# A hybrid attention, SSD and PEER layer on eight cores: the table of constants made on the chip, the bias rows spread inside SBUF

## The diff under test

GpSimd writes three iotas, and VectorE makes the table from them by memsets, comparisons and two reductions, ahead of its wait for the small tables. The upload of the table and its semaphore go; TensorE waits for `consts_ready`. Two of the old columns (`TRI`, `EYE_OWN`) become views of others. GpSimd spreads each bias row with a transfer that reads it from its SBUF partition, and the write to memory and the wait for it go.

```diff
-IDENT, FLIP, CUM, EYE, TRI, EYE_OWN, FUTURE, PAIR, IOTA = 0, 128, 256, 640, 672, 704, 736, 768, 832
-CONSTS = 848
+IDENT, FLIP, CUM, EYE, FUTURE, PAIR, IOTA = 0, 128, 256, 640, 672, 704, 768
+CONSTS = 784
+LAST = P - TO
+TRI, EYE_OWN = CUM + 2 * P + LAST, IDENT + LAST
...
-def constants():
...
         @block.sync
...
-            sp.dma_start(consts[:, :], consts_in).then_inc(consts_landed, 16)
             sp.dma_start(wdt[:, :, :], w_dt).then_inc(wdt_landed, 16)
...
         @block.gpsimd
         def _(pool):
 
+            pool.iota(ident, [[1, P]], base=0, channel_multiplier=-1, allow_small_or_imprecise_dtypes=True) \
+                .then_inc(offsets_ready, 1)
+            pool.iota(const(FLIP), [[-TO, J], [1, TO]], base=1 - TO, channel_multiplier=1,
+                      allow_small_or_imprecise_dtypes=True).then_inc(offsets_ready, 1)
+            pool.iota(const(IOTA, TOP), [[1, TOP]], base=0, channel_multiplier=0, allow_small_or_imprecise_dtypes=True) \
+                .then_inc(offsets_ready, 1)
+
             pool.wait_ge(row_staged, 1)
-            pool.dma_start(scratch_bias, bias_row[:, :]).then_inc(bias_out, 16)
-            pool.wait_ge(bias_out, 16)
             for h in range(HEADS):
-                shifted = bass.AP(tensor=scratch_bias.tensor, offset=h * ROW, ap=[[1, TO], [1, W]])
+                row = bias_row[h:h + 1, :]
+                shifted = bass.AP(tensor=row.tensor, offset=row.offset, ap=[row.ap[0], [1, TO], [1, W]])
                 rows = slice(h % J * TO, (h % J + 1) * TO)
                 pool.dma_start(bias_up[rows, h // J, :], shifted).then_inc(bias_landed, 16)
...
         @block.tensor
...
-                    pe.wait_ge(consts_landed, 16)
+                    pe.wait_ge(consts_ready, 1)
...
         @block.vector
...
             dve.memset(ones[:, :], 1.0).then_inc(ones_ready, 1)
             dve.memset(relb[BUCKETS:BUCKETS + 1, :], -BIG).then_inc(rel_ready, 1)
 
+            def make_consts():
+
+
+                old, own = slice(0, LAST), slice(LAST, P)
+                cum = lambda n, at, count: const(CUM + n * P + at, count)
+                chained(dve.memset(cum(1, 0, P)[old, :], -1.0))
+                chained(dve.memset(cum(1, 0, P)[own, :], 0.0))
+                chained(dve.memset(cum(2, LAST, TO)[old, :], 0.0))
+                chained(dve.memset(cum(2, 0, LAST)[own, :], 0.0))
+                chained(dve.memset(const(FUTURE, TO)[old, :], 0.0))
+                dve.wait_ge(offsets_ready, 3)
+                chained(dve.tensor_scalar(cum(0, 0, P), ident, 0.0, -1.0, ALU.is_lt, ALU.mult))
+                chained(dve.tensor_scalar(cum(2, 0, LAST)[old, :], ident[old, 0:LAST], 0.0, -1.0, ALU.is_lt, ALU.mult))
+                chained(dve.tensor_scalar(cum(2, LAST, TO)[own, :], ident[own, own], 0.0, None, ALU.is_ge))
+                chained(dve.tensor_scalar(const(FUTURE, TO)[own, :], ident[own, own], 0.0, -BIG, ALU.is_lt, ALU.mult))
+                chained(dve.tensor_scalar(const(FLIP), const(FLIP), 0.0, None, ALU.is_equal))
+                settle()
+                link(dve.tensor_scalar(ident, ident, 0.0, None, ALU.is_equal))
+                chained(dve.tensor_reduce(const(EYE, TO), ident.rearrange("p (j t) -> p t j", t=TO), AX_X, ALU.add))
+                settle()
+                dve.tensor_reduce(const(PAIR, TAIL), ident.rearrange("p (i n) -> p n i", n=TAIL), AX_X, ALU.add) \
+                   .then_inc(consts_ready, 1)
+                dve.wait_ge(consts_ready, 1)
+
+            make_consts()
             dve.wait_ge(smalls_landed, 16)
...
-            dve.wait_ge(consts_landed, 16)
             for a in range(HALVES):
```

More of the change, by code:

```diff
@@ L105, in bucket_selectors, with layer @@
     return (bucket[None, :] == np.arange(BUCKETS + 1)[:, None]).astype(np.float32)
-def constants():
[L110 to L129, removed]
+def layer(nc, x_t, weights, w_dt, smalls_in, key_mask, rel_bias, selectors, gains_in,
           subkeys, u_tab, v_tab, out):
-    scratch_bias = nc.dram_tensor("scratch_bias", (HEADS, ROW), F32, kind="Internal").ap()
     ctx = ExitStack()
@@ L271, in layer @@
         smalls_landed = sem("smalls_landed")
-        consts_landed = sem("consts_landed")
+        offsets_ready, consts_ready = sem("offsets_ready"), sem("consts_ready")
         wdt_landed = sem("wdt_landed")
@@ L278, in layer @@
         rows_landed = [sem(f"rows_landed{n}") for n in range(RING)]
-        bias_out = sem("bias_out")
         bias_landed = sem("bias_landed")
@@ L1628 @@
         "w_dt": dt.reshape(NC, P, SSM_HEADS).transpose(1, 0, 2),
-        "consts_in": constants(),
         "gains_in": np.concatenate([a["ffn_norm"][0].reshape(J, -1), a["final_norm"].reshape(J, -1),
@@ L1650 @@
     nc = bacc.Bacc("TRN2", target_bir_lowering=False, num_devices=CORES)
-    order = ("x_t", "weights", "w_dt", "smalls_in", "consts_in", "key_mask", "rel_bias", "selectors", "gains_in",
+    order = ("x_t", "weights", "w_dt", "smalls_in", "key_mask", "rel_bias", "selectors", "gains_in",
              "subkeys", "u_tab", "v_tab")
```

## The program it belongs to

```python
def rms_norm(x, gain):
    return x * rsqrt(mean(x * x, -1) + 1e-6) * gain

for l in range(1):
    proj = rms_norm(x, attn_norm[l]) @ w_in[l]
    q, k, v, z, xbc, dt_raw = split(proj, splits)
    # causal attention of 8 heads of 128, scores + bias_t[head, t5_bucket(t - s)]
    att = rms_norm(moba_attention(q, k, v, rel_bias), attn_out_norm[l])
    xbc = silu(causal_dwconv(xbc, conv_w[l], conv_b[l]))
    dt = softplus(dt_raw + dt_bias[l])
    # 16 heads of 64; cumulative sums of dt * a give the decays
    y = ssd(xs, dt, -exp(a_log[l]), b_ssm, c_ssm, d_skip[l]) * silu(z)
    x = x + concat([att, rms_norm_by_group(y, ssm_out_norm[l])]) @ w_out[l]
    # for each token 8 heads pick 16 of 16384 experts: rows of u_tab and v_tab
    x = x + peer_ffn(rms_norm(x, ffn_norm[l]), peer_wq[l], peer_subkeys[l], peer_u[l], peer_v[l])
out = rms_norm(x, final_norm)
```

## Where the time went without the edit

| | before |
|---|---|
| time, median of 3 | 448.56 us (446.77 to 451.6) |
| the profiled execution's own time | 443.81 us |
| span of its slowest core (core 7) | 441.9 us |
| spans of the cores | 434.9 to 441.9 us |
| busy share PE, DVE, ACT, POOL | 86%, 36%, 24%, 16% |
| DMA in the span | 140.83 MB, mean 319 GB/s |
| granted TensorE clock, core 7 | 0.922 |
| write of `scratch_bias`, 9.0 KB | 6.9 us from issue to landing |
| wait of PE for weights ahead of its first product | 3.6 us |

### Its profile

One profiled execution on the slowest core, in us unless ns is written; L12 is line 12 of the kernel. 1 busy time (PEld: TensorE's weight loads), 2 busy tenths in 40 slices (PEclk: granted clock), 3 DMA queues, 4 the chain that ended last, 5 costly groups with the idle time before them and its releaser, 6 DMA issues.

```text
span 441.9 us, 9020 instructions; the slowest of 8 cores (434.9 to 441.9 us)
## 1 busy us (share of the span) xinstructions
PE 378.9 (86%) x3884; PEld 259.4 (59%) x3884; DVE 157.2 (36%) x370; ACT 107.6 (24%) x218; POOL 70.2 (16%) x81
## 2 busy tenths in 40 slices
PE   5899999999998999946555588999899999887575
PEld 5688787777754767831222256877766666654111
DVE  1727433222544122210300755496443334332001
ACT  2202201200055210000000026785533332333000
POOL 0001200000000000000100047332134544431000
PEclk8696999999999999988687878999999999999769
DMA  7999999999999999999999889999999999999980
GB/s 194 324 332 338 324 341 341 337 340 331 344 341 331 337 346 334 336 337 346 331 351 335 311 260 306 328 338 330 325 332 333 301 336 331 334 329 336 321 294 32
DMA packets 16701, 140.83 MB, mean 319 GB/s; under 512 B 3359, under 2 KB 3913, under 8 KB 4685
## 3 DMA queue, kind: packets, MB, share of 16 engines
q1 hardware_dynamic: 6862, 82.66, 55.5%
q0 software_dynamic: 9504, 56.45, 38.7%
q10 hardware_dynamic: 296, 1.14, 0.9%
HBM read 150.90 MB, written 0.27 MB: 342 GB/s over the span
## 4 chain that ended last, share of the span: by engine, by line
PE 60%; DMA 29%; DVE 5%; issue 3%; ACT 2%; SPq 0%; DVEq 0%; POOLq 0%; ACTq 0%
PE ps L647 16%; DMA ring<-in_v_tab,swapped 9%; PE ps L979 9%; DMA ring<-in_weights 8%; DMA ring<-in_u_tab,wanted 7%; PE ps L634 6%; PE ps L991 5%; PE ps L882 3%; PE ps L1064 3%; PE ps L860 3%; DMA ring<-in_x_t 3%; DMA ring<-in_u_tab,eidx 3%; PE ps L701 2%; PE ps L903 2%; PE ps L785 1%
## 5 line engine op out<-in xcount | busy, mean ns | idle before, releaser
L647 PE MATMUL ps<-xg,ring 128*128 128x256 f32 x320 | 75.3, 395 | 5.0 <-DMA ring<-in_weights 3.6
L647 PEld LDWEIGHTS ps<-xg,ring 128*128 128x128 f32 x320 | 62.3, 197 | 17.8 <-DMA ring<-in_weights 3.8
L979 PEld LDWEIGHTS ps<-consts,ring 128*128 128x128 f32 x512 | 56.2, 143 | 25.7 <-issue 11.1
L979 PE MATMUL ps<-consts,ring 128*128 128x128 f32 x512 | 65.3, 280 | 6.7 <-DMA ring<-in_u_tab,wanted 4.4
L1064 PE MATMUL ps<-ring,vx 128*32 128x512 f32 x256 | 38.3, 672 | 8.2 <-DMA ring<-in_v_tab,swapped 7.0
L435 POOL DMA_INDIRECT ring<-in_u_tab,wanted x28 | 28.0, 998 | 41.1 <-PE ps L979 17.5
L634 PE MATMUL ps<-ring,uq 128*32 128x256 f32 x256 | 20.8, 477 | 14.7 <-DMA ring<-in_weights 13.9
L577 ACT ACTIVATE vx<-ps 128x512 f32<-128x512 f32 x44 | 24.4, 600 | 28.1 <-PE ps L979 28.0
L577 ACT ACTIVATE conv<-ps 128x512 f32<-128x512 f32 x44 | 24.7, 598 | 22.5 <-PE ps L979 22.4
L435 POOL DMA_INDIRECT ring<-in_v_tab,swapped x24 | 24.1, 1002 | 28.2 <-PE ps L979 17.0
L414 POOL IOTA rs_row<- 128x128 f32 x1 | 0.2, 242 | 167.9 <-DVE uq L1383 167.9
(11 more groups left out here) (276 smaller groups left out, 441.5 us busy)
## 6 DMA issues: line engine op xcount, KB each, us to landing
ring<-in_weights SPq DMA_DIRECT2D x37, 2048.0 KB, 29.5
ring<-in_x_t SPq DMA_DIRECT2D x4, 512.0 KB, 12.1
ring<-in_weights SPq DMA_DIRECT2D x2, 1024.0 KB, 12.0
conv<-in_subkeys ACTq DMA_DIRECT2D x1, 1024.0 KB, 14.3
ring<-in_u_tab,wanted POOLq DMA_INDIRECT x28, 29.3
consts<-in_consts_in SPq DMA_DIRECT2D x1, 424.0 KB, 15.9
ring<-in_v_tab,swapped POOLq DMA_INDIRECT x24, 34.5
hops<-scratch_bias POOLq DMA_DIRECT2D x8, 32.0 KB, 10.6
```

The source lines that it names most:

```text
L647: last = pe.matmul(ps[:, m % 2, 0:W], slab(n)[:, c * P:(c + 1) * P], xg[:, c, :], start=(c == 0), stop=(c == NC - 1))
L979: last = pe.transpose(ps[:, turn_bank(4 * at + q), i * P:(i + 1) * P], ring[:, row_slot(m), c * P:(c + 1) * P], ident)
```

## Expected

It took TensorE up to about 200 us, then the last weights' landing and gathers at the transfers' rate, as the bound; 1.3 us off that landing, most reaching the end, with no cost for table or spread, gave 447.3 us (443.5 to 450.8).

## Timing with the edit

Slower: a run takes 2.4% more time than it did.

| | before | after |
|---|---|---|
| time, median | 449.27 us (6 runs, 446.77 to 451.6) | 452.81 us (6 runs, 450.58 to 464.29) |
| ratio of the medians | | 1.0079 |
| ratio of the executions described below | | 1.0239, 95% interval 1.013 to 1.0348 |
| profiled execution, span of its slowest core | 441.9 us | 450.1 us |
| busy PE, summed | 378.9 us | 411.9 us |

The ratio of 1.0239 leaves out the executions in which one die ran slower than the other, while every count by clock further down takes all executions whose cores are on record.

What follows compares the result with a forecast made beforehand.

Steps and rivals of the forecast that it cites:

- most likely no change: Whole kernel: a time within 1% of the kernel before, given a chance of 0.82; faster by over 1% had 0.11.
- the forecast range: Whole kernel: the predicted time of 447.3 us was given a range of 443.5 to 450.8 us.
- The table is cheap and early: Kernel start: some 13 small VectorE operations, about 3 us, and three iotas fit VectorE's 5.76 us idle before its first product.
- The rival written down: Kernel start: late iotas or reductions end the table some 5 us after the window: 454 us; slower by over 1%: 0.07.
- 1.3 us off the weights: Weight transfers: dropping the table's 424 KB upload, at some 335 GB/s, brings the last weights' landing forward by 1.3 us.
- The last weights, whose landing at 237.1 us: Chain of waits after about 200 us: this landing releases the rest, and bytes removed early should bring it forward.
- Saving the round through memory is worth nothing: Bias spread: off the chain, since TensorE reaches the bias product at 90.44 us without a wait, long after the 10.6 us spreads.
- Most of the gain reaches the end, well inside the spread of the runs: Kernel end: most of the 1.3 us should arrive, since gathers follow the last weights at the transfers' rate.

## Afterwards

### Why the prediction was wrong

It forecast 447.3 us and most likely no change; the median of the measured job was 452.81 us. That is 1.0079 times the median of the kernel before; the ratio of the selected executions is 1.0239. Both kernels are compared below by pairs of cores (0 and 1, 2 and 3, and so on), which fall together; a pair is undisturbed where its lower mean clock is 0.895 or more.

**The main cause.** The change makes the executions rare in which TensorE keeps its clock. It brings the weights forward, and that takes away a wait of TensorE inside 64 products of the output projection near 205 us. In the trace of before all eight cores waited 0.3 to 5.8 us for weights there. In three traces of the changed kernel 17 of 20 cores ran them without any wait, in one burst of 8.5 to 10.5 us. In or just behind that burst pairs of cores fall to a granted clock of 0.81 and stay there for about 160 us. The pairs of cores 0 to 3 stayed undisturbed in 37 of 80 cases before and in 5 of 44 after. So the changed kernel had no execution below 441 us in 22, and the kernel before 7 in 40. A wait put back by hand, with no transfer edited, brought the undisturbed pairs to 13 of 26 (one wait of 1.9 us) and 12 of 14 (three of 1.2 us), and executions of 433.9 to 439.6 us came back, 5 in 20. On the same chip in the same job the changed kernel without the wait had 2 of 16 and the kernel before 19 of 34. If the pairs were independent draws, 2 of 16 against 13 of 26 would come by chance once in some 70 times, and against 12 of 14 once in some 13,000.

**What this does not explain: the 452.81 us itself.** It needed worse luck than one fall. All six executions of that job ended on a core whose mean clock was 0.859 or lower, three of them on core 7. In the profiled one core 7 was at 0.81 twice: from 21.1 us, long before the 64 products, to 180.4, and again from 229.4 us, inside its own 64 products, which ran late there (223.2 to 232.7 us), to 390.0. In two later jobs the changed kernel ended on a core below 0.86 in 5 of 16 executions, and its medians were 447.55 and 449.95 us, inside the forecast range, beside 448.5 and 449.28 for the kernel before. Over all jobs it is 11 of 22 for the changed kernel and 18 of 40 for the kernel before, so no run shows that the change brings these deeper cases. The two executions of the changed kernel that count in the 1.0239 had cores at mean clocks down to 0.827 themselves, so that ratio doesn't set like clock against like.

**What the level costs.** The slower of cores 0 and 1 of the kernel before took 436.1 us where undisturbed and 445.8 us where its mean clock was 0.86 to 0.895 (medians of 18 and 13 executions): some 10 us. Below 0.86 it took 456.6 us (9 executions). The trace shows how: TensorE at 0.81 frees the ring's slabs later, and the transfers of core 2 fell from 343 to 203 GB/s between 320 and 340 us. With three pauses and at 1.00 that core had 308 GB/s there. Cores 4 to 7 pay next to nothing for one such fall: core 4 was at 0.81 there too, with its transfers 0.99 busy, and ended at 436.1 us beside 435.3 before:

```profile
320.00:340.00 20.00, 19.44 (x229) 13.42 (x229) 6.63 (x12) 5.81 (x12) 7.16 (x8) 0.81 0.99 329
```

Why these have the slack and cores 0 to 3 have not was not tested.

**The table is cheap and early: right.** Some 3 us of VectorE's work were estimated, inside an idle stretch of 5.76 us. The table was done at 3.9 us and the first product on VectorE began at 7.15 us in place of 6.89, released by the small tables as before. The rival written down, that a late table would shift every product to give 454 us, came near the time by another way; no part of it happened.

**1.3 us off the weights: right in direction, too small.** The upload's bytes were priced at 1.3 us. The first transfer of 2 MB of weights had landed in full at 26.0 to 26.3 us (three traces) in place of 28.5 and 27.8 (the kernel before, with its own expert tables and with zeros in them). By the end of the projection the lead was 2.4 to 6.1 us (207.6 and 209.9 us before, against 203.8 to 205.2). One trace of each leaves room for luck: the two kernels of the old kind, alike up to there, differ by 2.3 us themselves.

**"The last weights, whose landing at 237.1 us": a misreading.** The wait in the chain that ends there is for the 33rd of 37 transfers of 2 MB. The transfers of before, in its profile (issue, first and last start; then issue to landing, shortest, median, longest):

```profile
L393 SPq DMA_DIRECT2D ring<-in_weights x37: 327/328/2762, 7.9 to 223.7; - x37
DMA to landing us min/median/max: 8.3/29.4/44.8
```

The last was issued at 223.7 us and landed at 263.3 us on that core. The forecast did not hang on it, as the transfers are at least 80% busy up to there too.

**Saving the round through memory is worth nothing: missed.** It is on no chain, as predicted. But with the spread from SBUF alone, the upload left in, the projection's last weights landed at 205.2 us, 2.4 us or more ahead. The eight spreads took 0.66 to 0.71 us of all transfer engines in place of 0.87 to 1.81, by the packets of the eight cores. The rest of its lead is not explained.

**Most of the gain reaches the end, well inside the spread of the runs: the step that failed.** The prediction carried the 1.3 us to the end by the transfers' rate, took TensorE's speed as given and had no term for what a filled wait does to its clock. At an equal clock the gain is there: the slower core of a pair took 444.6 us after and 445.8 before (cores 0 and 1 at 0.86 to 0.895), 444.6 and 446.4 (cores 2 and 3, likewise), 429.2 and 432.8 (cores 4 and 5, undisturbed), 1.2 to 3.6 us less. But the end is that of the worst of four pairs, and the step from one clock level to the other, 10 us, outweighs it. That step is what the runs showed in place of the small gain, with undisturbed pairs down from 37 of 80 to 5 of 44; how far the first job's 452.81 lies above it is the draw told above.

The Trainium skill, in "TensorE: Matmul & The Clock Gate", section "Seeing it yourself", tells of a limiter on peak current that takes a whole die to 13/16 of the clock. The level agrees with the 0.81 here. In these traces it is a pair of cores that falls, and not a die: in the first trace of the changed kernel cores 4 and 5 fell at 257.9 us and cores 6 and 7 of the same die at 21.1 and 229.4.

What stays open. Pair by pair the link is loose: in the nine traces without made pauses, 9 of 16 pairs that ran the 64 products unbroken fell in them or just behind, and so did 4 of 19 pairs in which a core waited for weights, those within 1.3 us of the wait's start. Falls came also at 192 and 258 us, outside the 64 products, and at 21 and 46 us in two traces of the changed kernel. The kernel before loses 43 of its 80 pairs too, so the pause lowers the odds and does not remove the cause. The pauses thin out the products of each core and of all eight together, so which of the two counts is not separated. And whether the change costs time in the median is not shown: the medians of the three jobs were 452.81, 447.55 and 449.95 us against 449.27, 448.5 and 449.28.

### What to carry to other kernels

Where all eight cores compute, read the granted clock of each core and stretch before a gain is priced in transfers: a wait that is filled can cost more in clock than it gave in time, and one step of 10 us hides gains of 2 us. Compare kernels core by core at equal clock, and count how often each level comes; a median over the slowest core mixes both, and so does a ratio of the few fastest executions. Where the transfers set the pace anyway, spreading dense products over the time that the weights need is a trial, not a recipe: here it gave back undisturbed pairs (12 of 14 beside 2 of 16) and no faster median (451.95 us beside 449.95).

### What the runs showed of the hardware

- A third level of TensorE's clock, 0.81 of 2.4 GHz, beside 0.50 (1.2 GHz) and 1.00 (2.4 GHz): 32 recorded products of the input projection took 8.62 us at 0.81 in place of 7.10 at 1.00. All 23 falls of a pair in eleven traces held 159 to 163.4 us and then ended, whatever TensorE did then, and the two cores of a pair fell within 0.3 us of each other.
- What TensorE did before: 14 of the 23 falls came at 204.5 to 210.6 us, 0.6 to 6 us after the clock had risen from 0.50 to 1.00 in the 64 products. Two came at 229.3 to 230.2 us, in the same products of pairs that ran late, and four at 257.5 to 259.2 us, 3 to 5 us after another such rise. Through 45 to 190 us, with TensorE busy nearly all the time at 1.00, the undisturbed cores stayed at 1.00.
- Eight spreads of 32 KB from one SBUF partition each to 32 partitions, in 2-KB packets, landed in 9.5 us (median) beside 10.6 us from memory, and their packets took 0.66 to 0.71 us of the 16 engines beside 0.87 to 1.81.
- A memset of 96x128 took 0.17 us, comparisons of 128x128 0.19 to 0.23 us, a strided reduction of 128x128 to 128x32 0.38 us on VectorE; an iota of 128x128 took 0.23 us on GpSimd.
